# Cached pages of a decode attention, all requested by one engine in the order in which their places come free

## What was changed

The value pages' requests leave GpSimd's program. The sync engine requests both kinds. Places and counts stay as they are; only the order of requests within the sixteen page units is new: K0 V0 K1 V1 K2 V2 K3, then K4 V3 K5 V4 K6 V5 K7 V6 V7.

```diff
-            pool.wait_ge(page_in, 16)
-            for i, (name, n_dma) in enumerate(units):
-                if name[0] == "V":
-                    pool.wait_ge(*last_use[units[i - RING][0]])
-                    load_pages(pool, name)
...
-            for i, (name, n_dma) in enumerate(units):
+            pages = [(w, b) for b in range(3) for w in "KV"] + [("K", 3)]
+            for b in range(3, NB):
+                pages += [("K", b + 1), ("V", b)] if b + 1 < NB else [("V", b)]
+            first_page = units.index((("K", 0), PAGES))
+            names = [name for name, _ in units]
+            names[first_page:first_page + 2 * NB] = pages
+            for name in names:
+                i = units.index((name, dict(units)[name]))
...
-                if name[0] == "V":
-                    continue
...
-                if name[0] == "K":
+                if name[0] in ("K", "V"):
                     load_pages(sp, name)
```

## What the kernel has to compute

```python
past = (cache_k[l][page_table].reshape(Bd, past_len, H_A, 2, DK_A),
        cache_v[l][page_table].reshape(Bd, past_len, H_A, DV_A))
...
s = jnp.einsum('bqhcd,bkhcd->bhcqk', q, k, preferred_element_type=F32) * (DK_A ** -0.5)
p = jax.nn.softmax(jnp.where(mask, s, -jnp.inf), axis=-1)
a = p[:, :, 0] - lam * p[:, :, 1]
return jnp.einsum('bhqk,bkhd->bqhd', a, v.astype(F32))
```

## Where the time went without the edit

| | |
|---|---|
| median of three runs | 1489.04 us (1485.4 to 1490.74) |
| the profiled execution | 1491.79 us, its span 1490.1 us |
| TensorE busy | 89% of the span, mean granted clock 0.956 |
| VectorE, ScalarE, GpSimd busy | 45%, 15%, 4% |
| DMA | 506.36 MB, mean 340 GB/s |
| chain that ended last | TensorE 67%, DMA 24%, VectorE 5% |
| 64 key pages, sync engine | 4.3 us from issue to landing (median) |
| 64 value pages, GpSimd | 5.9 us from issue to landing (median) |

### Profiler output for the unedited kernel

The page is one execution under the profiler, slowest core; times in us unless marked ns, Lnnn a source line. Parts: engine busy times, 40 slices in busy tenths (PEclk is TensorE's granted clock), DMA queues, the critical chain, the costliest instruction groups (busy, mean ns, idle before and its releaser), DMA issues.

```text
span 1490.1 us, 40389 instructions
## 1 busy us (share of the span) xinstructions
PE 1325.7 (89%) x16345; PEld 719.5 (48%) x16346; DVE 668.6 (45%) x1478; ACT 221.0 (15%) x485; POOL 65.4 (4%) x118
## 2 busy tenths in 40 slices
PE   5998989999999889999999797978877979888996
PEld 3455656466666544544444343434433434444443
DVE  2444547456542645444454343424332534443445
ACT  2135532311111110000000000000000000000002
POOL 2021410000011000000000000000000000000000
PEclk8999999999999799999999999989888999999999
DMA  9955992950294679699999999999999998998983
GB/s 327 332 173 182 365 401 95 375 192 1 64 356 189 241 311 421 256 430 429 429 429 429 428 428 427 428 429 428 429 429 429 428 428 358 430 427 345 424 341 127
DMA packets 66779, 506.36 MB, mean 340 GB/s; under 512 B 6720, under 2 KB 6984, under 8 KB 39876
## 3 DMA queue, kind: packets, MB, share of 16 engines
q1 hardware_dynamic: 59220, 482.82, 78.9%
q0 software_dynamic: 7504, 22.80, 4.6%
HBM read 500.48 MB, written 5.11 MB: 339 GB/s over the span
## 4 chain that ended last, share of the span: by engine, by line
PE 67%; DMA 24%; DVE 5%; issue 2%; ACT 1%; SPq 0%; POOL 0%; DVEq 0%; ACTq 0%
PE psum L625 63%; DMA region<-in_w_down 12%; DMA ring<-in_w_down 9%; PE psum L870 2%; DMA ring<-in_w_gu 2%; DMA ring<-in_w_ada 1%; DVE rstd L1803 1%; DVE region L1408 1%; DVE small L1593 0%; PE psum L902 0%; DVE region L1553 0%; DVE small L1557 0%; DVE ring L1811 0%; DVE region L1923 0%; ACT region L2316 0%
## 5 line engine op out<-in xcount | busy, mean ns | idle before, releaser
L625 PE MATMUL psum<-ring,cT 128*32 128x256 f32 (+1 forms) x5344 | 348.6, 406 | 65.0 <-DMA ring<-in_w_gu 47.0
L625 PEld LDWEIGHTS psum<-ring,cT 128*32 128x32 f32 x5344 | 172.8, 115 | 225.4 <-issue 75.1
L625 PE MATMUL psum<-region 128*32 128x256 f32 (+8 forms) x3402 | 254.0, 398 | 22.7 <-DMA region<-in_w_down 16.1
L2076 DVE TENSOR_TENSOR region<-region,psum 128x1280 f32<-128x1280 f32 x108 | 160.7, 1488 | 251.6 <-PE psum L625 251.6
L625 PE MATMUL psum<-ring,region 128*32 128x256 f32 (+3 forms) x2752 | 210.7, 382 | 14.2 <-DMA ring<-in_w_down 11.7
L625 PEld LDWEIGHTS psum<-region 128*32 128x32 f32 (+5 forms) x3402 | 114.9, 115 | 141.2 <-issue 75.9
L625 PE MATMUL psum<-region,ring 128*128 128x320 f32 x576 | 166.1, 445 | 0.1
L625 PEld LDWEIGHTS psum<-ring,region 128*32 128x32 f32 (+2 forms) x2752 | 110.9, 118 | 99.2 <-issue 49.2
L625 PEld LDWEIGHTS psum<-region,ring 128*128 128x128 f32 x576 | 110.2, 195 | 50.3 <-issue 9.4
L625 PE MATMUL psum<-region,cT 128*32 128x256 f32 x1952 | 120.1, 387 | 11.9 <-DMA region<-in_w_gu 11.9
L2198 ACT ACTIVATE region<-psum 128x512 f32<-128x512 f32 (+9 forms) x175 | 79.0, 457 | 317.8 <-PE psum L625 227.2
(11 more groups left out here) (372 smaller groups left out, 836.1 us busy)
## 6 DMA issues: line engine op xcount, KB each, us to landing
ring<-in_w_gu SPq DMA_DIRECT2D x95, 2048.0 KB, 21.1
region<-in_w_gu SPq DMA_DIRECT2D x33, 2048.0 KB, 27.3
ring<-in_w_down SPq DMA_DIRECT2D x32, 2048.0 KB, 20.2
region<-in_w_down SPq DMA_DIRECT2D x32, 2048.0 KB, 16.7
ring<-in_w_in SPq DMA_DIRECT2D x9, 2048.0 KB, 17.0
ring<-in_cache_k SPq DMA_DIRECT2D x64, 256.0 KB, 4.3
ring<-in_cache_v POOLq DMA_DIRECT2D x64, 256.0 KB, 5.9
ring<-in_w_ada SPq DMA_DIRECT2D x8, 2048.0 KB, 13.6
```

The source lines that it names most:

```text
L625: return pe.matmul(out, lhsT, rhs, start=start, stop=stop, skip_group_check=True)
L2076: dve.tensor_tensor(acc_pairs[:, r], acc_pairs[:, r], psum[:, B_SUM:B_SUM + GROUPS, 0:NT], ALU.add)\
```

## Expected

The sync engine's request line was taken to bound the attention: 88 requests x 1.09 = 96 us, the last at about 220, losing 11 to 14 us that nothing returns. From 1488 us this gave 1502 us, range 1496 to 1508.

## Measured

New time over old: 1.0159, so slower.

The changed kernel takes 1512.17 us (median of four; 1507.71 to 1514.9), the kernel before 1488.38 us beside it: a ratio of 1.0159, 95% interval 1.0137 to 1.0181.

What follows compares the result with a forecast made beforehand.

Steps and rivals of the forecast that it cites:

- The cause: Decode attention: sync engine becomes the bottleneck; a batch's 16 requests take 17.4 us, against about 10 us between batches' products.
- The size in the attention: Last value page lands at 222 to 225 us, where its product began at 211.33: 11 to 14 us lost.
- the spacing: Sync engine's page requests in the attention: 1.09 us apart back to back, so 88 requests take 96 us.
- some two batches before the end: Attention's loss of 11 to 14 us is first seen some two batches before the last value product.
- The step that failed: Next projection's weights, requested behind the pages near 221 us, land during the attention's tail and cost little or nothing.
- Nothing later gave the time back: After the attention: its 11 to 14 us loss stays, since the expert weights' start hangs on TensorE's progress.

## Review

### Why the prediction was half right

- **The cause was named rightly and is shown.** The forecast was that the sync engine, with all 128 pages in its line, becomes the bottleneck of the attention, since each request costs it about 1.09 us, of which 0.33 are the issue. The changed kernel took 1512.17 us against 1488.38. With the page numbers as constants in place of the reads from SBUF, the same requests by the same engine in the same order went out 0.46 us apart, and the kernel took 1488.78 us, ratio 0.9994. So the main cause of the loss is the work on each page's number at run time: ahead of every request the engine reads the number from SBUF (0.27 us in the changed kernel's trace) and works on it in registers (0.15 and 0.04 us). Two engines had done this side by side, now one does it in line. How the time divides between the read and the register work was not tested.
- **The size in the attention was nearly right.** The forecast was that the last value page lands, and its product begins, at 222 to 225 us, 11 to 14 late. The product began at 225.69, 14.4 late. The term that was a little small is the spacing: 1.09 us was read within one batch, and it held for most requests, but seven of the 87 steps took 1.41 to 1.73 us. The mean was 1.13, some 3 us more over the line. The forecast also saw the loss only some two batches before the end, through late values; the first late product was that of batch 4, three before the last (192.01 in place of 185.03 us), and what TensorE waited for there were the keys of batch 6.
- **The step that failed: the weights behind the pages "should land while the attention's tail runs, and cost little or nothing".** They were in time for their own use, but I had not asked what else needs the DMA engines then. The sync engine asked for six units of 2 MB at 223 to 233 us, and the last of them landed at 259.7. The 32 KB of gate weights that GpSimd requests at 250.88 took 7.55 us to land in place of 2.95, with the DMA engines full (share 1.01 from 250 to 258 us). TensorE stood still for 5.06 us; its granted clock was 0.61 in the stretch from 258 to 264 us, a mean between its two levels of 1.2 and 2.4 GHz, against 1.00 for the same products before, and these gate products took 4.40 in place of 2.34 us. With two of the six units requested after the gate weights, and the attention ending as late as ever, the load took 2.96 and the products 2.34 us; the kernel took 1505.18 us, inside the forecast range of 1496 to 1508, and 13.8 us above the kernel before beside it. This step is worth 20.7 - 14.3 = 6.4 us of span in the profiled executions, and it put the result outside the range.
- **The rest lies within the spread.** The two profiled executions differ by 20.7 us of span, the medians by 23.8; the interval of the ratio, 1.0137 to 1.0181, is 20 to 27 us. In the same way the failed step is 6.4 us by the spans, but 23.8 - 13.8 = 10 by the medians.
- **Nothing later gave the time back,** as forecast: the shift was 20.7 us behind the gate products and 20.7 at the end.
- **The order was not to blame.** With all pages on the sync engine in the plain order, a batch's keys and then its values, the kernel took 1519.39 us, so undoing the order does not help. In that run the last value product began at 239.58 us in place of 225.69: in the attention the order in which places come free is the better one for a single line.

The Trainium skill says on the page "DMA: Bandwidth & Descriptors", section "Issuing engines are not separate DMA queues", that issuing from several engines saves only the sequencers' time to initiate, usually small beside the transfer. The first half agrees with this case: with the numbers known ahead, one engine was as fast as two had been (1488.78 us, ratio 0.9994). The second is not what was measured here: initiating a page took the sequencer 1.13 us, number included, beside 3.0 us from issue to landing, and sixteen requests, 18 us, outlast a batch of about 10 us. Where page and measurement differ, the measurement decides.

The Trainium skill's page "Perfetto Trace Analysis", section "DMA Optimizations", advises balancing DMAs over the issuing engines where the bottleneck is descriptor generation and the engine looks busy with slices. Here its remedy fits (two engines 1488.38 us, one 1512.17), though the requests' own slices fill only 0.33 of each 1.09 us: it is the distance from start to start that shows the bound.

### What to carry to other kernels

Price a request by the distance between two that go out back to back, the read of its address included, and multiply by the requests per stage; where that exceeds the stage, a second engine in the same role is worth keeping, or the addresses must be known ahead. When a list of transfers slips, ask not only whether its own data come in time but which small load by another engine will meet the bulk that now moves later. And a unit's deadline is the first wait that counts all its parts, not the use of its last part.

### What was not expected of the hardware

- Requests whose page number is read from SBUF go out 1.09 us apart on the sync engine, and 0.46 us apart with constant numbers. So a number known only at run time costs about 0.6 us a request, of which the read itself is 0.27.
- A 32 KB load that took 2.95 us in the kernel before took 7.55 us while weights from another engine's requests were still moving. The products that waited for it then took 4.40 in place of 2.34 us, behind a standstill of 5.06 us.
- The keys of the last batch landed in 2.8 to 3.7 us a page with the sync engine alone requesting, and in up to 7.7 us when GpSimd requested values at the same time.
